# An arena laid out by lifetimes, expert choice from the raw residual sum, and a rare path moved behind the programs' ends

### What does this kernel compute?

```python
y = jnp.concatenate([mix, xa], -1) @ w_out[i]
x = layer_norm(DEEPNORM_ALPHA * x + y, ln_g[i, 0], ln_b[i, 0])
f = hier_moe(x, moe_w_grp[i], moe_b_grp[i], moe_w_exp[i], moe_b_exp[i],
             moe_w_gate[i], moe_w_up[i], moe_w_down[i])
x = layer_norm(DEEPNORM_ALPHA * x + f, ln_g[i, 1], ln_b[i, 1])
...
def hier_moe(x, w_grp, b_grp, w_exp, b_exp, w_gate, w_up, w_down):
    def per_seq(xs):
        S = xs.shape[0]
        pg = jax.nn.softmax((xs @ w_grp + b_grp).astype(jnp.float32), -1)
        g_sel = jnp.argmax(pg, -1)
        g_prob = jnp.max(pg, -1)
        le = (xs @ w_exp + b_exp).astype(jnp.float32).reshape(S, N_GROUPS, EXPERTS_PER_GROUP)
        le = le[jnp.arange(S), g_sel]
        pe = jax.nn.softmax(le, -1)
        top_p, top_i = lax.top_k(pe, TOPK_IN_GROUP)
        top_p = top_p / jnp.sum(top_p, -1, keepdims=True)
        eid = g_sel[:, None] * EXPERTS_PER_GROUP + top_i
        ...
        hdn = jax.nn.silu(jnp.einsum('sd,edf->sef', xs, w_gate)) * jnp.einsum('sd,edf->sef', xs, w_up)
        hdn = hdn * gate[..., None].astype(hdn.dtype)
        return jnp.einsum('sef,efd->sd', hdn, w_down)
```

### What was edited?

Three things are done together.

- The arena is laid out so that parts whose users end early (0:4096) stand apart from parts that live through the attention. The ring's order of places becomes different for each layer, and some halves are issued behind earlier events: for layer 0 five of them behind steps that come before the attention's last, three more behind `s_pv` 40 in place of 48. For layer 1 likewise.
- The router works on the raw sum `z`. Its weights are multiplied by the norm's gain beforehand, and their column sums (`wsum`, and the bias's part in `bge`) are made once, in the stage `gw`. The logits are `rstd * (z @ W') - mean * rstd * wsum + bge`. The choice counts, for each score, how many rivals beat it (`beaten`, `place`). The softmax's weights (`gates`) move into `few_tokens`. `x` becomes `z - mean`; its root is applied by ScalarE and VectorE where `x_hi` and `x_lo` are written, gain and bias where gathered columns are copied (`xg`), and the full normalised `x` is made in `residual` at pair 6. The rows of gain and bias of the first norm, 2 of 0.52 MB each, are loaded with those of the second norm, when gathering has ended.
- `many_tokens` of every engine stands behind the end of its program and is reached by a branch; `few_tokens` is followed by the rest.

```diff
-        halves += [arena[:, 2048 + i * 2048:4096 + i * 2048] for i in range(5)]
...
+        low_half = [arena[:, a:a + 2048] for a in (0, 2048)]
+        late_half = [arena[:, a:a + 2048] for a in (4096, 6144, 8192)] + [ring[:, 1024:3072]]
...
+        halves = [[spare[:, :], low_half[0]] + slot_half[0] + [low_half[1]] + late_half + slot_half[1] + last_half,
+                  [spare[:, :]] + slot_half[0] + slot_half[1] + low_half + late_half + last_half]
...
                 for n in range(NHALF):
-                    if n < 4 and n % 2 == 0:
+                    if i == 0 and n == 1:
+                        e.wait_ge(*B.full("qt", 2))
+                    elif i == 0 and n == 2:
+                        e.wait_ge(*consumed(held[0]))
+                    elif i == 0 and n == 4:
+                        e.wait_ge(*B.full("pt", 5))
+                    elif i == 0 and n == 9:
+                        e.wait_ge(*consumed(held[1]))
+                    elif i == 1 and n in (1, 3):
                         e.wait_ge(*consumed(held[n // 2]))
-                    elif n == 5:
+                    elif i == 1 and n == 5:
+                        e.wait_ge(*B.full("mt5", 1))
+                    if n == 5:
+                        e.wait_ge(s_pv, (40, 72)[i])
+                    elif n == 8:
                         e.wait_ge(s_pv, (48, 80)[i])
                     elif n == 11:
                         e.wait_ge(*consumed(held[2]))
...
-                    e.wait_ge(s_x[t], 4 + 2 * i)
-                    turn_row(f"xr{i}{t}", 0, t, x)
-                    keep_on(psum[4], 1 + t)
-                    await_empty(f"xr{i}{t}")
...
+                for t, hf in ((0, 0), (0, 1), (1, 0), (1, 1)):
+                    if t and hf:
+                        keep_on(psum[4], 1)
+                    e.wait_ge(*B.empty(("oa", "ob")[i], 2 * hf + t))
+                    bk = claim(f"xr{i}{t}", hf)
+                    for q in range(NEAR):
+                        ins_ = e.transpose(bk[:, q * 128:q * 128 + 128], z[:, t, 512 * hf + q:512 * hf + 512:NEAR], ident)
+                    ins_.then_inc(B.sem_full(f"xr{i}{t}", hf))
...
-                keep_on(psum[4], 14)
+                keep_on(psum[4], 4)
                 e.wait_ge(s_sel, i + 1)
...
-                with e.If(n <= CAP):
-                    few_tokens(i, s)
-                    e.drain()
-                    e.sem_inc(s_join, 1)
-                with e.Else():
-                    many_tokens(i, s)
-                    e.drain()
-                    e.sem_inc(s_join, 1)
+                before[i] = nc.cur_bb
+                e.br_cond(n <= CAP, f"few{i}_pe", f"many{i}_pe")
+                nc.switch_bb(f"few{i}_pe", before[i])
+                few_tokens(i, s)
+                e.drain()
+                e.sem_inc(s_join, 1)
+                e.br(f"rest{i}_pe")
+                nc.switch_bb(f"rest{i}_pe", before[i])
...
-                    layer_norm(t, gain_loads, variance(t))
...
+                    rooted.append(variance(t))
+                    e.tensor_scalar(x[:, t, :], z[:, t, :], mvv[:, t, 0:1], None, ALU.subtract).then_inc(s_x[t])
...
+                own.step(e.tensor_tensor(beaten[:, :, :, 0:3], rivals(0), score.unsqueeze(3).broadcast_to([128, 10, 4, 3]),
+                                         ALU.is_ge))
+                own.step(e.tensor_tensor(beaten[:, :, :, 3:6], rivals(4), score.unsqueeze(3).broadcast_to([128, 10, 4, 3]),
+                                         ALU.is_gt))
+                settle()
+                own.step(e.tensor_reduce(tmp_all[:, 240:280], beaten.rearrange("p g j d -> p (g j) d"), AX.X, ALU.add))
+                settle()
+                own.step(e.tensor_scalar(ohg, place[:, :, 0, :], 1.0, None, ALU.is_lt))
+                settle()
+                e.scalar_tensor_tensor(pick, place[:, :, 1:5, :], 2.0, oh4, ALU.is_lt, ALU.mult).then_inc(s_sel)
+                low_part(i, 0, 0)
...
+            def norm_gains(i):
+                for w, name in enumerate(("ln_g_2", "ln_b_2")):
+                    e.dma_start(z[:, w, :], ins[name][i, 0].partition_broadcast(128)).then_inc(s_r, 16)
+                gain(0, ins["ln_g_2"][i, 1])
+                gain(1, ins["ln_b_2"][i, 1])
...
-            e.wait_ge(s_pv, 48)
-            norm_gains(0, 0)
```

More of the change, by code:

```diff
@@ L357, in build @@
         pos = sm(32)
-        tmp4 = [sm(96) for _ in range(4)]
+        tmp_all = sm(384)
+        tmp4 = [tmp_all[:, a:a + 96] for a in range(0, 384, 96)]
         sgt = ang.rearrange("p k n -> p (k n)").rearrange("p (t n) -> p t n", t=2)
@@ L366, in build, with rivals @@
         slot_gate = sm(8)
+        scores = kcB_all[:, 0:100].rearrange("p (g w) -> p g w", w=10)
+        def rivals(o):
+            return bass.AP(kcB_all.tensor, kcB_all.offset + o, [list(kcB_all.ap[0]), [10, 10], [1, 4], [1, 3]])
+        beaten = tmp_all[:, 0:240].rearrange("p (g j d) -> p g j d", g=10, j=4)
+        place = tmp_all[:, 240:280].rearrange("p (t g j) -> p t g j", t=2, g=5)
+        soft = tmp_all[:, 280:320].rearrange("p (g j) -> p g j", j=4)
+        shift = tmp_all[:, 320:360].rearrange("p (t n) -> p t n", t=2)
+        shifted = tmp_all[:, 0:160].rearrange("p (k n) -> p k n", k=KC)
+        halfsums = tmp_all[:, 160:240].rearrange("p (i w n) -> p i w n", i=2, w=2)
         zf = z[:, :, :].rearrange("p t d -> p (t d)")
@@ L551, in moe_tiles @@
                 B.work(f"xr{i}{t}", 2)
+            for t in range(2):
                 B.work(f"lg{i}{t}", 1)
-            B.work(f"lt{i}", 1)
             B.work(f"ct{i}", 1)
@@ L641, in sync_program @@
         def sync_program(e):
+            before = {}
             stage_of = {"mk0": ("kv0", 0), "mv0": ("kv0", 1), "mk1": ("mk1", 0), "mv1": ("mv1", 1), "ple": ("ple", 3),
@@ L712, in expert_half @@
                 src = half_source(i, n)
-                dst = halves[n % NHALF]
+                dst = halves[i][n % NHALF]
                 if len(src.shape) == 3:
@@ L734, in expert_loads @@
                 n = e.value_load(most_i, min_val=0, max_val=T)
-                with e.If(n <= CAP):
[L736 to L745, removed]
-                with e.Else():
[L747 to L757, removed]
+                before[i] = nc.cur_bb
+                e.br_cond(n <= CAP, f"few{i}_sp", f"many{i}_sp")
+                nc.switch_bb(f"few{i}_sp", before[i])
+                for n in range(NHALF, 96):
+                    e.wait_ge(s["wf"], half_done(n - NHALF))
+                    expert_half(i, n)
+                if after:
+                    e.wait_ge(s["wf"], last_use(11, 12))
+                    load(after[2], False)
+                    e.wait_ge(s["wf"], last_use(2, 3))
+                    load(after[0], False)
+                    e.wait_ge(s["wf"], last_use(9, 10))
+                    load(after[1], False)
+                e.br(f"rest{i}_sp")
+                nc.switch_bb(f"rest{i}_sp", before[i])
             expert_loads(0, ("n5", "oa0", "oa1"), ("m0", "m1", "ob0"))
@@ L766, in sync_program @@
             e.wait_ge(s_out, 32)
+            e.br("end_sp")
+            for i in range(2):
+                nc.switch_bb(f"many{i}_sp", before[i])
+                s, after = s_m[i], (("m0", "m1", "ob0"), ())[i]
+                for n in range(NHALF, 96):
+                    kind, p = BLOCKS[(n - NHALF) // 4]
+                    if kind == "d":
+                        e.wait_ge(s["dn"], 2 * p + 2)
+                    else:
+                        e.wait_ge(s["uf"], 8 * p + 8)
+                    expert_half(i, n)
+                if after:
+                    e.wait_ge(s["dn"], 16)
+                    for name in after:
+                        load(name, False)
+                e.br(f"rest{i}_sp")
+            nc.switch_bb("end_sp", before[1])
         def tensor_program(e):
+            before = {}
             def claim(stage, i):
@@ L1185, in gather @@
                         e.wait_ge(s["y1"], 2 * (2 * m - 1))
-                    elif m:
+                    else:
                         e.wait_ge(s["xa"], 2 * m + 1)
                         e.wait_ge(s["xb"], 2 * m + 1)
[L1189 to L1192, removed]
-                                for part in (x_hi, x_lo):
-                                    ins_ = e.matmul(bank[:, c * 256:c * 256 + 256], x_block(t, 4 * hf + 2 * b + c, part),
-                                                    one_hots[:, t, :], start=(t == 0 and part is x_hi),
-                                                    stop=(t == 1 and part is x_lo))
-                        ins_.then_inc(s["ga"])
+                    for part in (x_hi, x_lo):
+                        if m == 0 and part is x_lo:
+                            e.wait_ge(s_xl, 4 * i + 2 * hf + 2)
+                        for b in range(2):
+                            for c in range(2):
+                                for t in range(2):
```

(141 more changed lines are left out.)

314 lines of the change are left out of this document (155 added, 159 removed).

### Where does the old version spend its time?

One profiled execution on the slowest core, in us unless ns is written; L12 is line 12 of the kernel. 1 busy time (PEld: TensorE's weight loads), 2 busy tenths in 40 slices (PEclk: granted clock), 3 DMA queues, 4 the chain that ended last, 5 costly groups with the idle time before them and its releaser, 6 DMA issues.

```text
span 1111.4 us, 15624 instructions
## 1 busy us (share of the span) xinstructions
PE 1056.0 (95%) x6125; PEld 726.8 (65%) x6125; DVE 471.0 (42%) x1009; ACT 372.6 (34%) x721; POOL 111.6 (10%) x147
## 2 busy tenths in 40 slices
PE   6999999999999999899999999998989999999994
PEld 6967899999878889668644434337667834343432
DVE  4644656666446544666411111017664701111104
ACT  4354445555345454763111111012463201110100
POOL 0621101111001000340000000000132000000000
PEclk9999999999999999999999999999999999999998
DMA  9943576555346426009999999994346789999993
GB/s 334 218 148 124 181 228 211 168 182 198 136 168 226 139 76 244 4 4 399 384 423 421 421 421 421 419 391 146 111 184 240 328 349 421 421 420 421 421 414 123
DMA packets 93923, 296.98 MB, mean 267 GB/s; under 512 B 9951, under 2 KB 42895, under 8 KB 70287
## 3 DMA queue, kind: packets, MB, share of 16 engines
q1 hardware_dynamic: 92254, 290.08, 68.0%
q0 software_dynamic: 1584, 5.77, 1.4%
HBM read 294.58 MB, written 1.25 MB: 266 GB/s over the span
## 4 chain that ended last, share of the span: by engine, by line
PE 80%; DMA 9%; DVE 5%; ACT 3%; issue 2%; POOL 0%; SPq 0%; POOLq 0%; DVEq 0%; ACTq 0%
PE ps L843 34%; PE ps L1213 17%; PE ps L1243 8%; DMA w<-in_moe_w_up 5%; PE ps L784 4%; PE ps L1194 3%; DMA w<-in_moe_w_down 3%; PE ps L914 2%; PE ps L1254 2%; PE ps L947 2%; PE ps L928 2%; PE ps L791 1%; PE ps L837 1%; DMA w<-in_w_out 1%; PE ps L1069 1%
## 5 line engine op out<-in xcount | busy, mean ns | idle before, releaser
L1442 DVE TENSOR_TENSOR plo<-w,phi 128x1024 fp32r<-128x1024 f32 (+3 forms) x143 | 174.5, 1235 | 161.4 <-ACT phi L2065 160.3
L2065 ACT CAST phi<-w 128x1024 fp32r<-128x1024 f32 (+3 forms) x143 | 144.8, 1030 | 173.0 <-PE ps L843 155.7
L1213 PE MATMUL ps<-w,arena 128*64 128x512 f32 x576 | 149.7, 595 | 3.0 <-DMA w<-in_moe_w_up 3.0
L843 PE MATMUL ps<-hTr,phi 128*128 128x256 f32 x472 | 134.1, 284 | 0.0
L843 PE MATMUL ps<-hTr,plo 128*128 128x256 f32 x472 | 133.6, 283 | 0.0
L843 PE MATMUL ps<-yTr,phi 128*128 128x256 f32 x472 | 133.6, 283 | 0.0
L1911 DVE CAST hots<-ps 128x256 fp32r<-128x256 f32 x16 | 6.8, 425 | 214.2 <-PE ps L1225 214.2
L1213 PEld LDWEIGHTS ps<-w,arena 128*64 128x64 f32 x576 | 46.5, 137 | 76.1 <-issue 75.0
L843 PE MATMUL ps<-phi,yTr 128*128 128x512 f32 (+2 forms) x240 | 92.8, 387 | 3.5 <-issue 1.9
L843 PE MATMUL ps<-phi,hTr 128*128 128x512 f32 (+2 forms) x240 | 93.7, 390 | 0.0
L843 PEld LDWEIGHTS ps<-hTr,phi 128*128 128x128 f32 x472 | 90.6, 192 | 0.1
(11 more groups left out here) (305 smaller groups left out, 1725.6 us busy)
## 6 DMA issues: line engine op xcount, KB each, us to landing
w<-in_moe_w_gate SPq DMA_DIRECT2D x38, 1024.0 KB, 15.8
w<-in_moe_w_up SPq DMA_DIRECT2D x34, 1024.0 KB, 21.8
w<-in_moe_w_down SPq DMA_DIRECT2D x30, 1024.0 KB, 19.4
w<-in_w_up SPq DMA_DIRECT2D x22, 1024.0 KB, 7.4
arena<-in_moe_w_gate SPq DMA_DIRECT2D x18, 1024.0 KB, 18.4
arena<-in_moe_w_up SPq DMA_DIRECT2D x16, 1024.0 KB, 15.5
arena<-in_moe_w_down SPq DMA_DIRECT2D x16, 1024.0 KB, 16.5
w<-in_w_out SPq DMA_DIRECT2D x6, 2048.0 KB, 9.2
```

The source lines that it names most:

```text
L843: ins_ = e.matmul(o, l[a], r[b], start=first and i == 0, stop=last and i == 2, skip_group_check=group)
L1213: ins_ = e.matmul(bank[64 * ee:64 * ee + 64, :], xg[:, k, o:o + 64], half_view(kind, p, ee, ab)[:, c, :], start=(k == 0), stop=(k == 7))
L1442: e.tensor_tensor(plo[:, 0:m], slots[u % 3][:, j * m:j * m + m], phi[:, 0:m].bitcast(F32), ALU.subtract).then_inc(s_cut)
L2065: e.copy(pieces[p % 4][0][:, 0:m], slots[u % 3][:, j * m:j * m + m]).then_inc(s_cast)
```

### How fast was the old version?

| what | before |
|---|---|
| median of 3 runs | 1112.76 us |
| profiled execution: own time, span | 1113.22 us, 1111.4 us |
| TensorE busy, DVE busy, ACT busy | 95%, 42%, 34% |
| granted TensorE clock, mean of the run | 0.993 of full |
| moved by DMA | 296.98 MB, mean 267 GB/s |
| stretch 460:490 us (attention) | DMA share 0.02, 0.02, 0.00 |
| stretch 560:580 us (experts) | DMA share 1.01, 424 GB/s |
| DVE, choice of experts, first expert stage | 531.91 to 538.35 us, 33 steps of 0.14 to 0.20 us |
| DVE, one product of the normalisation of a tile (128x1024) | 1.27 to 1.30 us |
| TensorE clock in 760:770 us, behind the first expert stage | 0.83 of full |

### What was expected?

Expert stages were taken as bound by weight transfers from the ring's first freed place. Gather 9 us sooner less 2.6 us for rows, 6.4 us twice, plus 2 us for the jump: 1112.8 - 12.8 - 2 = 1098 us, 8 in 10 within 1091 to 1104.

### Faster or slower?

The edit hardly moved the run time (-0.48%).

The changed kernel takes 1105.15 us, median of 20 runs (1103.78 to 1113.53); the kernel before took 1112.57 us in 20 runs beside it (1110.33 to 1113.56). The ratio is 0.9952, with a 95% interval of 0.9941 to 0.9964: faster by 0.4 to 0.6%. The profiled execution took 1108.64 us with a span of 1106.5 us, so it is one of the slower of the 20; most lie between 1103.8 and 1106.8 us. It must be read with that in mind.

What follows compares the result with a forecast made beforehand.

Steps and rivals of the forecast that it cites:

- the extra work for the folded router weights: Extra VectorE work beside a long TensorE stretch; counted as nothing in the sum.
- The transfers bound the stage from the first freed place: Both expert stages: weight transfers bound them from the ring's first freed place, 198.7 and 198.6 us for 77 halves.
- The early loads alone buy nothing: Loading first halves during attention gains nothing alone; it only keeps the ring full if TensorE's first expert block comes sooner.
- The gather 9 us sooner in each stage: Between output projection and gather, 18.3 us before: routing on the raw sum was estimated to bring the gather 9 us sooner.
- Gathered columns copied as before: Copies of gathered columns in the expert stages: the prediction names no cost for them, and its sum has no term.
- 2.6 us per stage for the added rows: 1.05 MB of gain and bias rows move into the transfer-bound stretch, costing 2.6 us per stage.
- 2 us for the jump behind the first stage: TensorE starts 3.71 us late behind the first stage; taken for the jump over many-token code, 2 us counted as won.
- Nothing for the end: The program's end: the prediction names no change there, and its sum has no term for it.

### Why was the prediction right or wrong?

The forecast was 1098 us; the kernel took 1105.15 us (1112.57 before, ratio 0.9952). The gain comes from the two causes that were forecast. The expert stages, whose weights come as 96 halves of 1.05 MB into a ring of 19 places, end by their transfers, counted from the moment at which the ring's first place is freed, and choosing experts from the raw sum frees it sooner: in the profiled executions that moment moved from 25.9 us behind the output projection to 20.5 us in the first stage, and from 25.8 to 23.0 us in the second. And TensorE no longer waits behind the first stage for the jump over the many-token code. Between the two profiled executions the stages won 3.0 and 0.1 us and the stretch with that jump 3.3 us; the stretch ahead of the first stage won 1.0 us, so the extra work for the folded router weights, which the forecast put at nothing, shows no cost there; and the end lost 2.4 us. The gain is half the forecast one because the experts were not gathered 9 us sooner but 6.3 and 3.9 us, and because two costs that the sum put at nothing, slower copies and a later end, took 2 x 1.0 and 2.5 us.

- **The transfers bound the stage from the first freed place: right.** The stretch to the last down projection was 198.7 and 198.6 us before, and 198.7 us in both stages when the early loads alone were put into the kernel before. It holds where the first 19 halves have landed by then: with the early loads taken out of the changed kernel it was 206.8 us in the first stage, in which the transfers then ran without a rest from 501.5 us on.
- **The early loads alone buy nothing: right.** With them alone put into the kernel before, it took 1112.75 us against 1111.33 us, ratio 1.0006. That they matter once the route is shorter was said in a clause, and proved large: with them undone in the changed kernel the ratio was 0.9999 (0.996 had been expected), and the first stage ended 225.9 us behind its output projection, against 221.7 us with them and 224.7 us before. Each part alone gives nothing in the first stage; together they give 3.0 us. The ratio of 0.9999 has a lower clock in it too: eight of its ten executions had a mean clock of 0.986 to 0.989, and the other two, at 0.992, took 1108.4 us.
- **The gather 9 us sooner in each stage: this step failed, by its size.** It came 6.3 us sooner in the first stage (18.3 to 12.0 us behind the output projection) and 3.9 us in the second (18.2 to 14.3). Where the clock stayed at 1.00 it came 10.4 us behind, 7.8 to 7.9 us sooner; the missing 1.1 us of the estimate are not explained (the router's own products take 3.5 us in the new form and took 2 x 1.9 us in the old one, so they are not these). The rest is the clock: 32 products of 20 columns stand in the new router, and right behind them in the first stage, among them in the second, the granted clock fell to 0.50, which is 1.2 GHz. The fill of eight products that was to bridge the choice took 3.3 and 3.6 us, not 1.8. With one 256-column fill ahead of each half of the logits the clock stayed at 1.00 in the profiled execution and the six runs lay within 2.4 us, where the changed kernel's lay within 9.8 us (its executions with a mean clock of 0.983 to 0.988 took 1108.6 to 1113.5 us, the others 1103.8 to 1106.8 us). That fill bought no time: the ratio was 0.9969 (0.9956 to 0.9981). Nor does it prove the thin products guilty, since without it the clock stayed up in three of ten routers that were profiled.
- **Gathered columns copied as before: left out of the sum.** Gain and bias make these copies 1.0 us per half, where they took 0.6 and 0.7 us, so the first projection starts 4.9 to 5.1 us behind the gather's start, not 4.0: 0.9 to 1.1 us lost per stage.
- **2.6 us per stage for the added rows: right.** Without them 198.7 and 198.5 us, with them 201.2 and 201.3 us.
- **2 us for the jump behind the first stage: right in kind, too small.** With the moved code TensorE starts the next projection 20.7 us behind the last down projection, before it was 24.2 us: 3.4 us won. With the many-token path put back it was 26.3 us, with 6.44 us in which TensorE waits for nothing shown.
- **Nothing for the end: wrong.** Each program now jumps over the moved code to its end, and SyncE does so only when the output has landed. The end came 6.7 us behind the last product of the normalisation, before it was 4.2 us: 2.5 us lost. With SyncE's path alone put back it came 4.1 us behind, and the kernel took 1101.96 us, ratio 0.9914; a part of that time is the clock, which stayed up in the second stage of its profiled execution.

The Trainium skill, page "Runtime: NRT & Kernel Launch", section "Instruction fetch mechanics", says that branching "breaks sequential prefetch": where the target of a taken branch lies outside the two pages of instructions that are held, its page is fetched before the engine can go on. The two waits at the jumps agree: 3.71 us before the change, and 2.6 us at the end after it, with three packets of instructions in the DMA view between 1103 and 1107 us.

From the forecast to the measured median: 1098, and 2 x 1.1 us for the route at a full clock, 2 x 1.0 us for the copies, 2.5 us for the end, less 1.4 us for the jump and 1.0 us at the start that was not traced, make 1102.3 us. The remaining 2.9 us are the order of what the lower clock takes: 1.6 us in the first stage (12.0 - 10.4) and up to 3.9 us in the second (14.3 - 10.4), in the profiled execution. With the first of them alone the sum gives 1103.9 us, and the fastest executions took 1103.8 us. How often each falls in the 20 runs is not known from their mean clocks alone, so this last step is argued, not shown.

### What carries over to other kernels?

Ask of a full buffer ring when its first place comes free: a stage bound by transfers from there gains from whatever frees that place, and an earlier load helps only as far as the ring would not be full by then. Moving a rare path out of the way wins at the place it left and costs at each jump that it makes necessary, so leave it where the jump is hidden behind other work. When a path is shortened by thinner products on TensorE, look at the granted clock behind them in several executions, since a fill that was sized at the full clock took twice as long at the lower one here (3.59 us, not 1.82).

### What did the runs show of the hardware?

- The granted clock fell to its lower level while the profile shows TensorE busy all the time. Ahead of the fall in the first stage were 16 transposes and 32 products of 20 columns with a weight load of 128x128 each, 109 ns apiece (3.48 us for 32). It is run to run: over five kernels with this router the clock fell in four of five first stages and in three of five second stages. The Trainium skill, page "TensorE: Matmul & The Clock Gate", section "HAM oscillation — how this bites in real kernels", tells of waits between bursts as what brings the clock down; here the profile shows no wait (8.00 of 8.00 us busy), and the trace's busy share of 100% beside a clock of 0.51 says that a busy TensorE is no sign of a full clock.
- The wait at a jump over unused code was 3.71 us on TensorE before the change and 6.44 us with the path put back and the fill moved behind the jump; SyncE's jump at the program's end went with 2.6 us. With the code moved away TensorE's wait at the first place was gone.
- Two stages with quite different histories of loading (a burst that had just ended, and a ring whose last load was issued 16.8 us ahead of the freed place and had landed) took the same 198.7 and 198.6 us for 77 halves from the first freed place.
